# Transfers and scalings of the front reordered, the Toeplitz blocks in another buffer, more units of the weight stream cut in two

**Profile.** One profiled execution on the slowest core, in us unless ns is written; L12 is line 12 of the kernel. 1 busy time (PEld: TensorE's weight loads), 2 busy tenths in 40 slices (PEclk: granted clock), 3 DMA queues, 4 the chain that ended last, 5 costly groups with the idle time before them and its releaser, 6 DMA issues.

```text
span 1028.5 us, 11935 instructions
## 1 busy us (share of the span) xinstructions
PE 979.5 (95%) x5016; PEld 401.0 (39%) x5016; DVE 278.4 (27%) x583; ACT 115.5 (11%) x204; POOL 52.2 (5%) x41
## 2 busy tenths in 40 slices
PE   8899999999999999999999999999999999999996
PEld 6775534344333343434342423324332432433332
DVE  6885422131212212121121112122122112112122
ACT  3225300000100000000000000000000000000002
POOL 3950000000000000000000000000000000000000
PEclk9999999999999999999999999999999999999999
DMA  9779899999999999999999999999999999999995
GB/s 351 255 250 403 357 422 429 411 427 431 407 422 430 428 431 433 433 433 429 432 428 435 432 435 428 432 429 436 431 433 428 432 433 433 433 429 432 423 422 227
DMA packets 25118, 422.40 MB, mean 411 GB/s; under 512 B 2880, under 2 KB 4032, under 8 KB 10368
## 3 DMA queue, kind: packets, MB, share of 16 engines
q1 hardware_dynamic: 23504, 418.16, 95.9%
q10 hardware_dynamic: 1280, 2.25, 0.7%
q0 software_dynamic: 304, 1.57, 0.5%
HBM read 419.22 MB, written 1.57 MB: 409 GB/s over the span
## 4 chain that ended last, share of the span: by engine, by line
PE 64%; DMA 31%; DVE 3%; ACT 1%; issue 1%; SPq 1%; DVEq 0%; ACTq 0%
PE ps L1583 30%; DMA ring<-w_dn 30%; PE ps L1604 15%; PE ps L1678 6%; PE ps L1515 3%; PE ps L1343 3%; PE ps L1567 3%; PE ps L1295 1%; DMA arena<-consts 1%; PE ps L1598 1%; PE ps L1472 1%; PE ps L1643 1%; DVE ring L983 1%; PE ps L1328 1%; DVE ring L981 1%
## 5 line engine op out<-in xcount | busy, mean ns | idle before, releaser
L1583 PE MATMUL ps<-ring,arena 128*64 128x512 f32 x1152 | 255.1, 598 | 9.5 <-DMA ring<-w_gu 9.5
L1604 PE MATMUL ps<-ring,arena 128*64 128x512 f32 x1024 | 233.0, 604 | 17.9 <-DMA ring<-w_dn 16.9
L1583 PE MATMUL ps<-ring 128*64 128x512 f32 x896 | 198.6, 599 | 4.8 <-DMA ring<-w_gu 4.8
L1583 PEld LDWEIGHTS ps<-ring,arena 128*64 128x64 f32 x1152 | 80.5, 137 | 169.2 <-issue 157.4
L1604 PEld LDWEIGHTS ps<-ring,arena 128*64 128x64 f32 x1024 | 73.0, 138 | 164.4 <-issue 143.9
L1202 DVE TENSOR_SCALAR arena<-ps 128x512 f32<-128x512 f32 x32 | 22.1, 692 | 341.8 <-PE ps L1583 341.8
L1583 PEld LDWEIGHTS ps<-ring 128*64 128x64 f32 x896 | 62.9, 138 | 130.0 <-issue 122.1
L1198 DVE COPY arena<-ps 64x512 f32<-64x512 f32 x32 | 22.2, 694 | 215.0 <-PE ps L1604 215.0
L1567 PE MATMUL ps<-arena,xn 128*128 128x128 f32 x512 | 60.3, 276 | 0.0
L1678 PE MATMUL ps<-arena 128*128 128x512 f32 x128 | 59.2, 605 | 0.8 <-DVE arena L1198 0.8
L1567 PEld LDWEIGHTS ps<-arena,xn 128*128 128x128 f32 x512 | 58.5, 192 | 2.8 <-issue 2.8
(11 more groups left out here) (256 smaller groups left out, 505.2 us busy)
## 6 DMA issues: line engine op xcount, KB each, us to landing
ring<-w_gu SPq DMA_DIRECT2D x59, 4096.0 KB, 30.0
ring<-w_dn SPq DMA_DIRECT2D x28, 4096.0 KB, 28.5
ring<-w_gu SPq DMA_DIRECT2D x12, 1024.0 KB, 24.5
ring<-w_dn SPq DMA_DIRECT2D x8, 1024.0 KB, 25.6
ring<-w_gu SPq DMA_DIRECT2D x4, 2048.0 KB, 10.3
ring<-w_dn SPq DMA_DIRECT2D x3, 2048.0 KB, 14.4
ring<-w_in SPq DMA_DIRECT2D x5, 1024.0 KB, 14.8
ring<-w_out SPq DMA_DIRECT2D x4, 1024.0 KB, 18.9
```

The costliest lines, as they stand in the source:

```text
L1583: last = mm(ps[64 * h:64 * h + 64, 2 + 2 * e + b, :], operand(p)[:, k, 64 * e:64 * e + 64], r3(slot(n), 4)[:, k % 4, FE * b + 512 * h:FE * ...
L1604: last = mm(ps[64 * h:64 * h + 64, Y_BANK[e], :], act_t[e][:, (kf % 4) * P + (kf // 4) * 64:(kf % 4) * P + (kf // 4) * 64 + 64], r3(slot(n ...
```

**Timings so far.**

| | before |
|---|---|
| median of 3 executions | 1031.85 us (1030.86 to 1033.4) |
| profiled execution | 1030.67 us, span 1028.5 us |
| TensorE busy | 979.5 us (95%), granted clock 0.991 |
| VectorE, ScalarE, GpSimd busy | 278.4, 115.5, 52.2 us |
| moved by DMA | 422.40 MB, mean 411 GB/s |
| chain that ended last | TensorE 64%, DMA 31%, VectorE 3%, ScalarE 1% |
| TensorE L1583 (gate and up) | 2048 matmuls, 453.7 us |
| TensorE L1604 (down) | 1024 matmuls, 233.0 us |

**Reference program.**

```python
def reference(x, ...):
    hn = rmsnorm(x, norm_mix[l])
    proj = hn @ w_in[l]                                  # 1024 x 1536
    u, p, bg, cg, hv = jnp.split(proj, splits, axis=-1)  # 512 and four times 256 columns
    y_ssm = s5_mixer(u, ...)                             # state space model, 32 groups of 16
    y_pool = pool_mixer(p, pool_w[l], pool_scale[l])
    y_conv = short_conv_mixer(bg, cg, hv, conv_w[l])
    g = branch_norm[l]
    mixed = jnp.concatenate([rmsnorm(y_ssm, g[:s0]), rmsnorm(y_pool, g[s0:s1]),
                             rmsnorm(y_conv, g[s1:])], axis=-1)
    x = x + mixed @ w_out[l]
    x = x + moe_ffn(rmsnorm(x, norm_ffn[l]), ...)
    return rmsnorm(x, final_norm)

def moe_ffn(h, ...):                                     # the 4 best of 32 experts for each token
    gu = xb @ w_gu[e] + b_gu[e]                          # 1024 x 2048 for each expert
    gate = jnp.minimum(gu[:, :D_EXPERT], SWIGLU_LIMIT)
    up = jnp.clip(gu[:, D_EXPERT:], -SWIGLU_LIMIT, SWIGLU_LIMIT)
    act = gate * jax.nn.sigmoid(SWIGLU_ALPHA * gate) * (up + 1.0)
    return act @ w_dn[e] + b_dn[e]                       # 1024 x 1024 for each expert
```

**Change tried.** The memset of the Toeplitz blocks goes to the start of GpSimd's program, and the blocks lie in place 4. The first load of `w_u` is issued by ScalarE. The regrouping of u is issued ahead of the last three loads of front weights and not behind them. The sums of squares take a column of ones set by VectorE instead of the one loaded with the constants. The first table block is built ahead of the inverse roots. ScalarE scales four rows of `w_out` ahead of its wait for the last projections. Unit 1 is loaded in two halves, the first once `gb` has been used; the quarters of unit 0 wait for the Toeplitz blocks; units 11 and 17 are loaded in halves.

```diff
--- before.py
+++ after.py
@@ -58,8 +58,8 @@
 LOOPS = 6
 UNITS = PAIRS * PAIR_UNITS
 FIRST_UNITS = FIRST * PAIR_UNITS
-CUTS = {0: (0, 2, 4, 6, 8), 5: (0, 1, 2, 4, 6, 8), 6: (0, 4, 8), 7: (0, 4, 8), 10: (0, 4, 8)}
-EARLY = 7
+CUTS = {0: (0, 2, 4, 6, 8), 1: (0, 4, 8), 5: (0, 1, 2, 4, 6, 8), 6: (0, 4, 8), 7: (0, 4, 8), 10: (0, 4, 8), 11: (0, 4, 8), 17: (0, 4, 8)}
+EARLY = 9
 PIECES = {2: ((0, 1), (1, 2), (2, 3), (3, 4)), 3: ((0, 1), (1, 2), (2, 3), (3, 4)), 4: ((0, 4), (4, 6), (6, 8)), 5: ((0, 2), (2, 4), (4, 6), (6, 7), (7, 8))}
 
 
@@ -233,6 +233,7 @@
         self.pool_step = sem("pool_step")
         self.eps_ready = sem("eps_ready")
         self.bias_zero = sem("bias_zero")
+        self.ones_ready = sem("ones_ready")
         self.bgh_ready = sem("bgh_ready")
 
 
@@ -290,7 +291,7 @@
         sq_cp = r4(at(ring, 31744, 1024), 2, 2)
         conv_y = r3(at(ring, 31744, 512), 2)
         gb = [at(ring, 8192 + 2048 * i, 2048) for i in range(2)]
-        toep_f = at(ring, 8192, 4096)
+        toep_f = at(ring, 36864, 4096)
         toep = toep_f.rearrange("p (j g h) -> p j g h", j=L8, g=G)
         hc = [at(ring, 12288 + 2048 * i, 2048) for i in range(2)]
         zt = at(ring, 36864, 1024)
@@ -366,6 +367,7 @@
         scat = r4(at(arena, 7304, 256), NT, 2)
         scat_t = at(arena, 7560, 256)
         sel16 = at(arena, 7816, 128)
+        ones_sq = at(arena, 7944, 32)
 
         routes = r4(routes_f, 2, NT)
         posm, ghalf = (routes[:, i, :, 0:NE] for i in range(2))
@@ -454,10 +456,19 @@
 
         @block.sync
         def _(sync):
+            def regroup_u():
+
+                turned = u_pass.rearrange("(g h) (j x) -> j h g x", h=H, j=L8)
+                sync.wait_ge(s.ut_stored, 16)
+                for t in range(L8):
+                    sync.dma_start(u_f[H * t:H * t + H, :].rearrange("h (g x) -> h g x", g=8),
+                                   turned[L8 - 1 - t]).then_inc(s.u_ready, 16)
+
             for m, (k0, k1) in enumerate(k_split):
                 sync.dma_start(at(xn, TOK * k0, TOK * (k1 - k0)), x_t[:, TOK * k0:TOK * k1]).then_inc(s.ld_xt[m], 16)
                 if m == 0:
                     sync.dma_start(col, cols[:, 0:V_PW]).then_inc(s.ld_vec, 16)
+                    continue
                 sync.dma_start(r3(at(w_u, 512 * k0, 512 * (k1 - k0)), k1 - k0),
                                w_in_k[:, k0:k1, 0:512]).then_inc(s.ld_wu[m], 16)
             for n in range(2, FRONT_LOADS):
@@ -469,6 +480,8 @@
                     sync.dma_start(rcnt, r3(consts[:, C_RC:C_END], 2)).then_inc(s.ld_rc, 16)
                     sync.dma_start(col_w, cols[:, V_PW:V_END]).then_inc(s.ld_col, 16)
                 sync.dma_start(r3(wts(n), k), src).then_inc(loaded[n], 16)
+                if n == 7:
+                    regroup_u()
 
             def source(t, n):
                 e, u = n // PAIR_UNITS, n % PAIR_UNITS
@@ -492,7 +505,7 @@
                     if i == len(cuts) - 2:
                         sync.wait_ge(s.unit_used, credit(r, 0, n))
                     else:
-                        sync.wait_ge(s.first_used, r * EARLY + ({5: 0, 6: 4, 7: 5, 10: 6}[n] + i + 1))
+                        sync.wait_ge(s.first_used, r * EARLY + ({5: 0, 6: 4, 7: 5, 10: 6, 11: 7, 17: 8}[n] + i + 1))
                     o = slice(w * cuts[i], w * cuts[i + 1])
                     sync.dma_start(slot(n)[:, o], source(0, n)[:, o]).then_inc(landed[place(n)], 16)
 
@@ -508,6 +521,11 @@
             def first_quarter(i):
                 o = slice(i * UNIT // 4, (i + 1) * UNIT // 4)
                 sync.dma_start(slot(0)[:, o], source(0, 0)[:, o]).then_inc(landed[place(0)], 16)
+
+            def unit_half(r, n, i):
+
+                o = slice(i * UNIT // 2, (i + 1) * UNIT // 2)
+                sync.dma_start(slot(n)[:, o], source(0, n)[:, o]).then_inc(landed[place(n)], 16)
 
             def all_units(r):
                 for n in range(RING, FIRST_UNITS + 4):
@@ -524,12 +542,9 @@
                     else:
                         last_unit(r, n)
 
-            turned = u_pass.rearrange("(g h) (j x) -> j h g x", h=H, j=L8)
-            sync.wait_ge(s.ut_stored, 16)
-            for t in range(L8):
-                sync.dma_start(u_f[H * t:H * t + H, :].rearrange("h (g x) -> h g x", g=8),
-                               turned[L8 - 1 - t]).then_inc(s.u_ready, 16)
-
+            sync.wait_ge(s.k_full, 1)
+            unit_half(0, 1, 0)
+            sync.wait_ge(s.toep_moved, 16 * L8)
             for i in range(4):
                 if i < 3:
                     sync.wait_ge(s.proj_used, i + 1)
@@ -537,7 +552,7 @@
                     sync.wait_ge(s.front_used, 3)
                 first_quarter(i)
             sync.wait_ge(s.yt_full, 2)
-            stream(0, 0, 1)
+            unit_half(0, 1, 1)
             sync.wait_ge(s.xo_full, 8)
             stream(0, 0, 2)
             sync.wait_ge(s.front_used, 6)
@@ -552,7 +567,10 @@
                     sync.wait_ge(s.unit_used, credit(r, 0, 0))
                     for i in range(4):
                         first_quarter(i)
-                    for n in range(1, RING):
+                    sync.wait_ge(s.unit_used, credit(r, 0, 1))
+                    for i in range(2):
+                        unit_half(r, 1, i)
+                    for n in range(2, RING):
                         stream(r, 0, n)
                     all_units(r)
             for sig, n, i, h in ((s.fin_dve, 1, 0, 0), (s.fin_act, 1, 0, 1), (s.fin_dve, 2, 1, 1)):
@@ -567,6 +585,7 @@
             link = linker(pool, s.pool_step)
             tt = nc.gpsimd.tensor_tensor
 
+            nc.gpsimd.memset(toep_f, 0.0).then_inc(s.toep_zero, 1)
             pool.wait_ge(s.ld_vec, 16)
             pool.wait_ge(s.ld_cst, 16)
             tt(dsk, at(col, V_DS, 4).unsqueeze(2).to_broadcast([P, 4, H]),
@@ -592,9 +611,6 @@
             for g0 in (0, 8):
                 for part in range(2):
                     link(build_hc(g0, part))
-            pool.wait_ge(s.gbt_full, 8)
-            pool.wait_ge(s.k_full, 1)
-            nc.gpsimd.memset(toep_f, 0.0).then_inc(s.toep_zero, 1)
 
 
             pool.wait_ge(s.ld_rc, 16)
@@ -653,6 +669,7 @@
         def _(act):
             link = linker(act, s.act_step)
             A = nc.scalar.activation
+            act.dma_start(r3(at(w_u, 0, 1024), 2), w_in_k[:, 0:2, 0:512]).then_inc(s.ld_wu[0], 16)
             act.dma_start(at(prm, 0, S_BR), ssm[:, 0:S_BR]).then_inc(s.ld_lam, 16)
             act.dma_start(at(prm, S_BR, S_CR - S_BR), ssm[:, S_BR:S_CR]).then_inc(s.ld_ssm, 16)
             act.wait_ge(s.eps_ready, 1)
@@ -709,10 +726,6 @@
             for j in range(L8):
                 n = (j + 1) * H
                 act.dma_start(toep[P - n:P, j].rearrange("p g h -> p (g h)"), kt_sb[0:n, :]).then_inc(s.toep_moved, 16)
-            act.wait_ge(s.proj_full, 3)
-            A(bgs[:, :, :], r3(ps[:, 3, :], 2), ACT.Copy).then_inc(s.proj_out, 1)
-
-            act.wait_ge(loaded[6], 16)
 
             def scale_w_out(k):
                 n = 9 + k // 2 if k < 4 else 4 + k // 2
@@ -720,11 +733,10 @@
                     act.wait_ge(loaded[n], 16)
                 w = r3(wts(n), 2)[:, k % 2, :]
                 A(w, w, ACT.Copy, scale=at(col, V_BN + k, 1)).then_inc(s.w_out_ready, 1)
-            scale_w_out(4)
-            scale_w_out(5)
-
-            scale_w_out(6)
-            scale_w_out(7)
+            for k in range(4, NK):
+                scale_w_out(k)
+            act.wait_ge(s.proj_full, 3)
+            A(bgs[:, :, :], r3(ps[:, 3, :], 2), ACT.Copy).then_inc(s.proj_out, 1)
             act.wait_ge(s.poolmm, 1)
             act.wait_ge(s.front_used, 3)
             for k in range(2):
@@ -871,6 +883,7 @@
             v.memset(bias, 0.0).then_inc(s.bias_zero, 1)
             v.memset(epsc[:, 0:1], EPS)
             v.memset(epsc[:, 1:2], 4 * EPS).then_inc(s.eps_ready, 1)
+            v.memset(ones_sq, 1.0).then_inc(s.ones_ready, 1)
 
             def exp(o, x):
 
@@ -983,8 +996,8 @@
                 TT(o, o, t4, ALU.add if r else ALU.subtract).then_inc(s.gb_ready, 1)
                 dve.wait_ge(s.gb_ready, 2 * n + r + 1)
 
+            build_gb(0, 0)
             roots()
-            build_gb(0, 0)
             build_gb(0, 1)
             scale_u(0)
             scale_u(1)
@@ -1305,10 +1318,10 @@
 
             def add_squares(n):
 
-                pe.wait_ge(s.ld_cst, 16)
+                pe.wait_ge(s.ones_ready, 1)
                 pe.wait_ge(s.sq_x, n + 2)
                 for q in range(4):
-                    last = mm(ps[32 * q:32 * q + 32, 6, 0:TOK], ones[:, 0:32], sqx[:, 4 * n + q, :], start=(n == 0),
+                    last = mm(ps[32 * q:32 * q + 32, 6, 0:TOK], ones_sq, sqx[:, 4 * n + q, :], start=(n == 0),
                               stop=(n == 1), skip_group_check=True)
                 if n == 1:
                     last.then_inc(s.ss_part, 1)
@@ -1319,7 +1332,7 @@
                 elif k == 6:
                     pe.wait_ge(s.ss_moved, 1)
```

(5 more changed lines are left out.)

**Predicted.** It took the weight stream to bound the kernel after the front, and the front's chain to decide when experts start. Front 5.5 plus gaps 0.7 made 6.2 us off 1031.85, so 1025.6 us, range 1022.5 to 1029.0.

**Outcome.** About level: a run takes 0.27% less time than it did.

The changed kernel takes 1028.67 us (median; 1027.1 to 1031.6) where the kernel before takes 1031.77 us in the same rounds. The ratio is 0.9973, 95% interval 0.9964 to 0.9981: 2.8 us faster, between 2.0 and 3.7.

The account below looks back on a forecast made before the run.

Parts of the forecast that it names:

- The end moves by as much as the front: After the front: the end moves by as much as the weight stream starts earlier, plus closed gaps; front 5 to 6 us shorter.
- The skip addition at about 0.3 us: In the front: 64-column addition, 3.00 us beside GpSimd's memset, should cost about 0.3; u arrives about 1 us before needed.
- The scalings: Behind the projections: ScalarE's scaling of four w_out rows moves into its idle time, up to 2 us, some perhaps taken back.
- The way to the other side: Toeplitz transfers queue behind front weights and the half unit; TensorE and unit 0's quarters stand 8 us longer; about 1034 us; slower 0.04.
- Everything VectorE builds behind the first table block comes some 2 to 2.5 us earlier: In the front: the 2.0 us table block moves into a wait ahead of the roots at 21.55; second projections some 4 us earlier.
- The halves of units 11 and 17 close perhaps 0.5 to 1 us of gaps: In the expert weight stream: loading these two units in halves closes perhaps 0.5 to 1 us of DMA gaps.

Follow-up runs that it names:

- three late parts alone: Kernel before plus early memset (new buffer, unit 0's quarters waiting for the Toeplitz blocks), early regrouping of u, early w_out scalings: 1027.28 us against 1030.96, ratio 0.9966.

**Why the prediction was wrong.**

The cause of the 2.8 us (ratio 0.9973) is a front shorter by 4.0 us in the trace, won in two late stages. In the first the memset moved away from VectorE's skip addition (of 64 columns, 3.00 us before), with u regrouped early enough for the step ahead of it: 2.2 us. In the second ScalarE's scalings of `w_out` moved off the path between the projections and the branch products, and the Toeplitz transfers came in time, as the quarters of unit 0 (the first 4 MB of expert weights) now wait for them: 1.9 us. Put into the kernel before by themselves, with the new buffer and the held quarters, these parts gave a ratio of 0.9966 (0.9951 to 0.9981). The forecast was 6.2 us and 1025.6 us. The time moved the way forecast, but the size was twice too large. Step by step:

- "The end moves by as much as the front": right. The experts began 4.03 us earlier, and the last loads of down weights still began 3.99 us earlier at 981 us.
- The skip addition at about 0.3 us once the memset is gone, with u there in time: right. It took 0.23 us and not 3.00; with the memset put back the kernel took 1030.93 us, 2.3 us more than the changed kernel, and the addition 3.00 us again. That run kept the early u, which by itself won nothing at that step (5.78 us from the first use of the tables to the step behind the addition, 5.79 before the change), and the memset alone could have given at most 0.79 us, as TensorE waited 1.09 us for u just ahead. By the Trainium skill's page "SBUF — State Buffer", section "SBUF: two separate sides", GpSimd and VectorE's two-port modes share a pair of ports under an exclusive lock, held for a whole instruction. The trace agrees: with the memset put back, a copy of 16 columns lasted 3.58 us and ended with the memset of 3.51 us, where such a copy took 0.16 us just before. The addition, issued behind that copy, ended with it.
- The scalings, forecast at up to 2 us: the size came true, the mechanism only in part. With them put back, the branch products started 2.0 us later and the experts 1.5 us, and the kernel took 1030.09 us. But in the kernel before TensorE also waited 1.66 us in that place for the last Toeplitz transfer (landed at 66.97 us; 256 KB took 11.6 us beside unit 0). That wait was not in the forecast, and the scalings moved without it would have given some 0.2 us, an estimate: the branch products start 1.88 us behind the product with the Toeplitz blocks, and 66.97 + 1.88 is 68.85, where they started at 69.02. That the change removed this wait too was luck for the forecast.
- The way to the other side, Toeplitz transfers that queue behind other loads and hold TensorE: it did not come. They were in at about 60.3 us, where before it was 67.0.
- "Everything VectorE builds behind the first table block comes some 2 to 2.5 us earlier", so second projections 4 us earlier: wrong, and this is the step that failed. TensorE first used the tables 0.17 us later than before (43.02 and 42.85 us), and the second projections came 1.95 us earlier. I took the 2.0 us of the table block out of VectorE's chain and did not look at when that chain starts. The change puts the first load of `w_u` ahead of the eigenvalues on ScalarE's queue; VectorE's first use of them moved from 3.94 to 5.74 us. The 2.0 us were eaten by these 1.8. Since the roots now also stand behind a table block, TensorE waited 2.61 us for them, which it did not before. The late parts without any of this reached the second projections at 48.34 us, against 48.53 with it.
- With the load order of the eigenvalues alone put back (ahead of `w_u`), the tables were used at 41.01 us, 1.84 us earlier than before the change, and the second projections came at 46.52 us. Yet the kernel took 1028.19 us: the lead ended in a wait of 3.02 us for the tokens of the residual sum. Their 1 MB took 10.7 us, as the 4 MB of unit 0 had been issued just ahead; the change lets all four quarters go together once the Toeplitz blocks are there. With the quarters behind the tokens as well, the tokens took 5.5 us and the kernel 1025.36 us, ratio 0.9945 (0.9927 to 0.9962): 5.7 us, nearly the forecast gain. So the forecast time was about that of a front whose loads stood in the right order. I had priced no load that the change reorders. The Trainium skill's page "DMA: Bandwidth & Descriptors", section "Queues, rings and completion order", says that each DMA engine takes turns between the queues it has work for; the trace agrees in that the load on its own queue was slowed but not held until unit 0 was in: from 68 to 70 us of the changed kernel its queue moved 0.39 MB and that of the weights 0.41 MB.
- "The halves of units 11 and 17 close perhaps 0.5 to 1 us of gaps": nothing of it is seen. With all changes to the weight stream undone, the half of unit 1 too, the kernel took 1028.88 us, ratio 0.9973 again; a share as small as that could hide in the interval (0.9959 to 0.9987). From the 24 matmuls ahead of the first expert to the end of the span, the profiles of five kernels with the new stream took 911.1 to 913.0 us and three with the old one 910.9 to 912.5. So gaps of DMA ahead of the last point where a full ring stops it look free. By the windows that point lies near 260 us: DMA stood at 0.85 from 260 to 270 us before, at 0.86 and 0.92 in the two windows from 250 to 270 after. TensorE does not wait on the stream until about 460 us (457 after); what is loaded earlier only fills the ring sooner.

What stays open: the trace gives 4.0 us at the experts and 3.4 us in the span, the medians 3.1. Of the four profiles with a hole of 2.6 to 2.8 us in TensorE ahead of the roots' product, two had the granted clock at half for some 3.4 us behind it, and lost 1.5 to 1.7 us. How often that falls on the timed executions was not measured. The share of each late part in the kernel before, one by one, was not measured either.

**What to carry to other kernels.**

Where a weight stream runs through a ring, find the last time that the full ring stops DMA; only what moves the consumer ahead of it, or the stream behind it, moves the end. When a change reorders loads, read the landing of each small load that an engine waits for, as carefully as the engine's own work: 24 KB behind 512 KB, and 1 MB behind 4 MB, took back half of a gain here. Where an engine waits twice in a row, or two waits end at the same time, price both: moving one alone wins little. Keep long memsets of GpSimd out of stretches where VectorE's short copies are on the path.

**What was not expected of the hardware.**

- In one stretch TensorE idled 2.6 to 2.8 us in four kernels; in two of these profiles the granted clock then fell to 1.2 GHz (0.66 in the mean of 25 to 30 us), in two it stayed at 2.4 GHz. Where the hole was 1.0 to 1.5 us it stayed in both profiles taken.
- VectorE's product for the roots' diagonal, 256 columns with both inputs in SBUF, took 1.56 us in the kernel before, 2.02 with the three late parts alone and 2.16 in the changed kernel. In each it ended 0.28 or 0.29 us behind the end of the GpSimd product that was running when it began (22.83, 22.80 and 24.68 us), so its time went by how much of that instruction was left.
